# Weight loads in four pieces of 32 partitions, and gates and convolution ahead of attention in the recurrence's fills

**Profiler page.** One profiled execution on the slowest core, in us unless ns is written; L12 is line 12 of the kernel. 1 busy time (PEld: TensorE's weight loads), 2 busy tenths in 40 slices (PEclk: granted clock), 3 DMA queues, 4 the chain that ended last, 5 costly groups with the idle time before them and its releaser, 6 DMA issues.

```text
span 432.2 us, 14838 instructions; the slowest of 8 cores (421.8 to 432.2 us)
## 1 busy us (share of the span) xinstructions
PE 337.0 (78%) x6632; PEld 269.4 (62%) x6632; DVE 151.2 (35%) x353; ACT 116.6 (27%) x245; POOL 3.2 (1%) x10
## 2 busy tenths in 40 slices
PE   0599999989997989687886867777665765869992
PEld 0344444448776878577665766676564765868992
DVE  1542436444760486017363434205202300100113
ACT  3316386684033412173022300133002200000002
POOL 1000000001000000000000000000000000000000
PEclk9999999998996999699898997799878789889998
DMA  7999233047332327393529997589999999980000
GB/s 190 323 328 342 92 97 97 0 122 230 114 102 99 100 99 246 94 309 139 196 65 288 334 329 284 198 262 306 281 331 340 335 343 336 340 350 6 5 5 26
DMA packets 13038, 87.30 MB, mean 202 GB/s; under 512 B 1584, under 2 KB 1840, under 8 KB 2992
## 3 DMA queue, kind: packets, MB, share of 16 engines
q1 hardware_dynamic: 12672, 85.31, 60.0%
q0 software_dynamic: 304, 1.05, 0.7%
HBM read 86.09 MB, written 0.26 MB: 200 GB/s over the span
## 4 chain that ended last, share of the span: by engine, by line
PE 64%; issue 16%; DVE 10%; ACT 6%; DMA 2%; DVEq 0%; SPq 0%; ACTq 0%
PE ps L1244 25%; PE ps L1232 14%; PE ps L1249 5%; PE ps L1423 2%; DMA x_win<-x_window 2%; PE ps L1400 2%; PE ps L1266 1%; DVE tt L1085 1%; PE ps L1257 1%; PE ps L1455 1%; PE ps L1390 1%; PE ps L1334 1%; ACT uv L809 1%; DVE wt L1077 1%; PE ps L1314 1%
## 5 line engine op out<-in xcount | busy, mean ns | idle before, releaser
L1232 PE MATMUL ps<-xn,w_raw 128*128 128x512 f32 x144 | 65.5, 611 | 0.0
L1244 PE MATMUL ps<-xs_own,w_raw 128*64 128x64 f32 (+1 forms) x1024 | 42.4, 245 | 11.0 <-issue 8.8
L1232 PEld LDWEIGHTS ps<-xn,w_raw 128*128 128x128 f32 x144 | 27.9, 196 | 36.2 <-issue 36.2
L1244 PEld LDWEIGHTS ps<-xs_own,w_raw 128*64 128x64 f32 x1024 | 38.8, 158 | 13.4 <-issue 12.6
L1002 DVE TENSOR_TENSOR f_in<-ps,rstd 128x256 f32<-128x256 f32 x11 | 4.7, 425 | 62.6 <-PE ps L1244 62.6
L709 ACT ACTIVATE f_silu<-f_in 128x128 f32<-128x128 f32 x11 | 3.4, 311 | 71.1 <-DVE f_in L1002 71.1
L1085 DVE TENSOR_TENSOR tt<-tt,ps 64x128 f32<-64x128 f32 (+1 forms) x48 | 13.8, 287 | 23.6 <-PE ps L1423 23.2
L1244 PE MATMUL ps<-z,w_raw 128*64 128x64 f32 x512 | 19.0, 236 | 3.0 <-issue 3.0
L1244 PEld LDWEIGHTS ps<-z,w_raw 128*64 128x64 f32 x512 | 18.2, 151 | 3.1 <-issue 3.1
L1423 PE MATMUL ps<-qb,wt 64*64 64x32 f32 x512 | 12.1, 229 | 8.8 <-issue 6.0
L1105 DVE TENSOR_TENSOR state<-state,ps 128x256 f32<-128x256 f32 x7 | 3.0, 422 | 45.3 <-PE ps L1455 45.3
(11 more groups left out here) (249 smaller groups left out, 586.2 us busy)
## 6 DMA issues: line engine op xcount, KB each, us to landing
w_raw<-weights SPq DMA_DIRECT2D x43, 1024.0 KB, 9.1
w_raw_rwkv<-weights SPq DMA_DIRECT2D x12, 1024.0 KB, 12.4
w_raw_xn<-weights SPq DMA_DIRECT2D x6, 1024.0 KB, 12.4
w_raw_att<-weights SPq DMA_DIRECT2D x6, 1024.0 KB, 12.5
x_win<-x_window SPq DMA_DIRECT2D x4, 512.0 KB, 8.2
w_raw_beside<-weights SPq DMA_DIRECT2D x2, 1024.0 KB, 30.2
w_raw_tmp<-weights SPq DMA_DIRECT2D x2, 1024.0 KB, 9.8
w_raw_mix<-weights SPq DMA_DIRECT2D x2, 1024.0 KB, 11.0
```

Source lines behind the costliest of these rows:

```text
L1232: ins = t_.matmul(ps[:, bank(u), 0:many], w[:, c:c + P], given, start=(k == 0), stop=(k == KT - 1))
L1244: ins = t_.matmul(ps[r, bank(u), a * width:(a + 1) * width], w[:, c + r.start:c + r.stop], given, start=(p == first_of_unit[u]), stop=True ...
```

**Starting point.**

| | us |
|---|---|
| median of 3 runs | 436.25 (433.12 to 437.05) |
| profiled execution, its own time | 433.72 |
| its span in the trace, slowest core (of 421.8 to 432.2) | 432.2 |
| PE busy / weight loads busy | 337.0 / 269.4 |
| DVE busy / ACT busy | 151.2 / 116.6 |

**Computes.**

```python
proj = rmsnorm(x, norm_mix_pre) @ w_in         # RWKV | conv | attention | gates
y_a = rwkv7_time_mix(p_rwkv, ...)              # delta-rule recurrence over tokens
y_b = short_conv_mix(p_conv, conv_w)
y_c = dilated_attention_mix(p_attn)            # 3 head groups, joint softmax
g_a, g_b, g_c = split(sigmoid(p_gate))
merged = g_a * (y_a @ wb_a) + g_b * (y_b @ wb_b) + g_c * (y_c @ wb_c)
x = x + rmsnorm(merged @ w_out, norm_mix_post)
gate, up = split(rmsnorm(x, norm_ffn_pre) @ w_ffn_in)
x = x + rmsnorm((silu(gate) * up) @ w_ffn_out, norm_ffn_post)
```

**Patch.** Each slot is loaded by four DMAs of 32 partitions instead of one of 128, and the count that TensorE waits for is four times as large. The order of the slots inside the recurrence is another: gates 2 and 3, the convolution and gates 0 and 1 come first, attention after them, with gate 4, the convolution's branch and gate 5 between its steps, and its values and branch last. The slots are the same ones.

```diff
@@ -49,6 +49,8 @@
 LEVELS = 6
 RAWS, BESIDE = 7, 2
 TAIL = 68
+PIECES = 4
+PIECE = P // PIECES
 NEAR = 256
 CLASSES = 4
 PER_CLASS = SEQ // CLASSES
@@ -92,10 +94,10 @@
     for j in range(1, NJ):
         slots += [("ws", 7 + j, 4 + j), ("second",)]
     slots += [("ws", 11, 13), ("second",)]
-    slots += mine(ATT_T) + [("pair", ATT_T + CJ)] + near_keys + [("absorb", 0), ("absorb", 1), ("score", 0), ("score", 1)]
-    slots += tail(0) + [("turn", 0)] + tail(CONV_T + CJ) + [("turn", 1)] + tail(CONV_T + 2 * CJ) + [("px", 0), ("px", 1)] + mine(CONV_T)
-    slots += near_values + [("pv_far", 0), ("pv_far", 1), ("pv_near",)]
-    slots += gate(4) + gate(5) + [("branch_c",)] + gate(2) + gate(3) + gate(0) + gate(1) + [("branch", 1, 0), ("branch", 1, 1)]
+    slots += gate(2) + gate(3) + tail(0) + tail(CONV_T + CJ) + tail(CONV_T + 2 * CJ) + mine(CONV_T) + gate(0) + gate(1)
+    slots += mine(ATT_T) + [("pair", ATT_T + CJ)] + near_keys + [("absorb", 0), ("absorb", 1), ("score", 0), ("score", 1)] + near_values
+    slots += [("turn", 0), ("turn", 1)] + gate(4) + [("px", 0), ("px", 1), ("branch", 1, 0), ("branch", 1, 1)] + gate(5)
+    slots += [("pv_far", 0), ("pv_far", 1), ("pv_near",), ("branch_c",)]
 
     slots += [("branch", 0, 0), ("branch", 0, 1)]
     slots += [("out", g, half) for half in range(2) for g in range(2)]
@@ -471,7 +473,7 @@
             raw_prev.append(held[i])
             raw_after.append(max([free[i]] + raw_after[-1:]))
             held[i], free[i] = n, slot_end[n]
-        raw_turn = [16 * raw_of[:n + 1].count(raw_of[n]) for n in range(N_SLOTS)]
+        raw_turn = [16 * PIECES * raw_of[:n + 1].count(raw_of[n]) for n in range(N_SLOTS)]
 
         def slot_mark(n):
             return marks[slot_end[n]]
@@ -562,7 +564,9 @@
                 elif i > GATE_HOME:
                     sp.wait_ge(products_done, marks[AFTER_BRANCHES])
                 src = x_tok[:, slots[n][1]] if slots[n][0] == "px" else weights[n]
-                sp.dma_start(raws[raw_of[n]][:], src).then_inc(raw_loaded[raw_of[n]], 16)
+                for i in range(PIECES):
+                    r = slice(i * PIECE, (i + 1) * PIECE)
+                    sp.dma_start(raws[raw_of[n]][r], src[r]).then_inc(raw_loaded[raw_of[n]], 16)
 
             for i in range(4):
                 sp.dma_start(x_win[:, 2 * i:2 * i + 2], x_window[:, 2 * i:2 * i + 2]).then_inc(x_loaded[i], 16)
```

**Forecast.** It took TensorE, standing at issue while instruction fetches wait behind weight loads, as the bound: 36 us of gaps saved, minus 8 for the recurrence, plus about 4 of clock, 32 us net, for 404 us, range 388 to 426.

**After the run.** Change in run time: +15.8%.

The changed kernel takes 505.4 us (503.4 to 509.3), 1.158 times the time before (95% interval 1.149 to 1.167). I had forecast 404 us. Ratios compare only executions in which neither half of the chip ran slowed, so they can differ a little from the quotient of two medians. The profiled execution has a span of 505.1 us on its slowest core.

The account below looks back on a forecast made before the run.

Parts of the forecast that it names:

- TensorE is the bound where the change acts: From 95 to 390 us TensorE computes or stands at issue (43.6 and 21.9 us of the chain), with weights ready.
- The fetches of TensorE's instructions stand behind weight loads: Beside busy DMA engines, TensorE's 16 KB instruction fetches wait behind a weight load, leaving gaps up to 4 us long.
- A quarter of a load lasts 0.8 us: For weight slots: a 1 MB load lasts 3.1 us at 335 GB/s, a quarter of it 0.8 us.
- Three quarters of 48 us of gaps go away: Of 65.5 us of issue between 95 and 390 us, 48 are fetch gaps; three quarters, 36 us, are saved.
- 32 us: Forecast net gain for the whole kernel, after the recurrence's take-back and the clock's give-back.
- The 8 us that the recurrence was to take back: In the recurrence, its own chain of VectorE and ScalarE takes some 8 us of the 36 us saving back.
- the 4 us of clock: TensorE's clock, 0.87 instead of 0.95 because of standing still, gives back about 4 us.
- Less standing still gives clock back: TensorE's clock of 0.87 instead of 0.95 follows the standing still; less of it gives back about 4 us.
- The other order counts as nothing: New slot order spreads loads into the half-idle DMA stretch but frees attention's buffers later; counted as nothing either way.
- Issuing four DMAs instead of one costs SyncE about 1 us a slot, less than a load: On SyncE, issuing four DMAs costs about 1 us a slot, less than a slot's 3.1 us.
- The way to slower: Fetches wait as long behind four small loads; late softmax costs TensorE 8 us at recurrence's end: 444 us; slower by over 1% 0.06.

**Why the prediction was wrong.**

The change turned out 16% slower, where 7% faster was forecast. The main cause is the shape of the pieces: four DMAs that each write 32 neighbouring partitions with all 16 DMA engines move 225 GB/s, where one DMA of 128 partitions moves 335 to 350 GB/s. A row of 8 KB took 590 ns instead of 309. The pieces alone, in the old order, took 500.4 us (1.162 times the time before); the same number of DMAs with every fourth partition in each took 427.1 us (0.993). The Trainium skill, "SBUF — State Buffer", section "Door 1: The DMA port swizzle", says that partitions 0 to 31 reach only half of the 16 ports by which DMAs write to SBUF, with about 218 GB/s as their ceiling. The trace agrees in size, with 225 GB/s for such pieces, 3% above that figure, and 332 GB/s for every fourth partition; no run here shows the ports themselves.

Point by point:

- *TensorE is the bound where the change acts; it stands still at issue beside loads, and not for want of weights.* Right, and it is why a slower load costs time at all. Each slot lay ready 19 us or more ahead even in the changed kernel. With most feed-forward loads cut to a quarter, the feed-forward stage fell from 118.1 to 68.5 us.
- *The fetches of TensorE's instructions stand behind weight loads.* Right that late fetches are what stops TensorE: every gap of this kind begins after the same instruction, the 187th of a block of 256, 20 gaps with 50.3 us in all before and 28 with 87.4 us after. Where most feed-forward loads were left out, fetches came 4.0 us apart and the gaps were gone. That a fetch waits behind one whole load is what the runs speak against (below).
- *A quarter of a load lasts 0.8 us.* This is the step that failed first. It took 3.1 us for 1 MB and divided by four, as if the rate were the same wherever a load writes. A piece of 256 KB at 225 GB/s takes 1.17 us, and a whole slot 4.7 us instead of 3.1.
- *Three quarters of 48 us of gaps go away.* This failed too, by itself. The 48 us were well estimated (50.3 us). But with pieces that run at full rate, every fourth partition in each, 48.2 us of gaps remain, fetches beside loads are still 7.0 us apart, and the kernel gained 0.7%, not 32 us. Nor did rows of 2 KB help (51.5 us). That a gap and one load had about the same length, 3 us, was a coincidence that I took for a mechanism. The 8 us that the recurrence was to take back and the 4 us of clock hang on gaps that didn't go away, so no run shows them.
- *Less standing still gives clock back.* TensorE stood still more and not less, and the clock went the other way: its mean over the profiled core fell from 0.920 to 0.867, in the stretch from 345 to 385 us from 0.87 to 0.74, and TensorE's busy time over the kernel rose from 337.0 to 365.6 us with the same instructions.
- *The other order counts as nothing.* Right: alone it took 0.9991 times the time before (0.9952 to 1.0029).
- *Issuing four DMAs instead of one costs SyncE about 1 us a slot, less than a load.* Right in effect: an issue took 0.42 us in the median, 1.7 us for four against 0.33 us for one, and as many issues with every fourth partition in each cost nothing.
- *The way to slower,* attention's values awaited late, 444 us, was the wrong one. A rate of the loads that depends on their shape wasn't among the ways I had looked at.

The weights kept the DMA engines busy for 388 us (76.8% of 505.1) instead of 259 us (60.0% of 432.2), and the kernel lost 73 us by it. The fetch gaps grew by 37 us and TensorE's busy time, at the lower clock, by 29 us; the first projection waited 8.9 us longer for its inputs. By stage, the recurrence with its fills takes 23.8 us more, the output projection 6.0 and the feed-forward stage 33.4. The stretch from 390 to 430 us shows how it happens: it was free of loads before (1086 matmuls in 40 us at a clock of 0.98) and is loaded now (554 at 0.73).

What stays open is what makes a fetch late beside loads. Its own packet of 16 KB took about 1.0 us before and 1.3 us after in the median, so most of the delay lies outside that packet. It is neither the number of DMAs queued (four times as many left 48.2 us of gaps) nor the number of rows (four times as many again left 51.5 us), and it costs more as the rate falls (87.4 us).

**What to carry to other kernels.**

Cutting a load by partitions changes which part of SBUF the DMA engines write at one time; if a load has to be cut, let every piece span all partitions, for instance every fourth one, and measure a row's time before counting on the old rate. Here no way of cutting brought more than 0.7%. Where TensorE has its weights and still stands still at issue beside busy DMA engines, count its instructions between the gaps, and compare them with the instruction queue's fetches. Where both show the same beat, the total DMA time matters even when every load arrives in good time. And a gap as long as some transfer is no proof that it waits for that transfer.

**What the runs showed of the hardware.**

- 32 neighbouring partitions written by 16 DMA engines: 225 GB/s, 8 KB rows at 590 ns. 32 partitions, every fourth one: 332 GB/s, 309 ns. Reading every fourth row of HBM with 32 neighbouring partitions: 223 GB/s, 582 ns.
- DMAs of 256 KB queued one after another lose little against 1 MB: 332 GB/s between 345 and 385 us against 350. The 4-byte packets, 16 for each DMA, took 9 ns, and 17 ns on average with neighbouring partitions.
- Fetches of 256 instructions for TensorE, 16 KB each, come 3.7 to 4.0 us apart beside no loads and about 7 us apart beside loads at 320 to 350 GB/s, with gaps of TensorE of 1 to 5 us. When a fetch is late TensorE stops after the 187th instruction of a block of 256, in every profile of this case, and goes on 2.2 to 3.0 us after the fetch's start in nearly all of these 180 gaps. The Trainium skill, "Runtime: NRT & Kernel Launch", section "Instruction fetch mechanics", says that instructions are fetched in blocks of 16 KB while the engine executes, and that the cost is mostly hidden; the trace agrees on the blocks (53 packets, 0.87 MB) and not on the hiding, with 50.3 us of gaps at the ends of blocks in the kernel before.
